# Memory value units between the output projection's units, and exponentials of the memory attention kept in PSUM

## The edit

Five of the eight value units are put between the output projection's units, the other three stay behind it; the order of the fetched weights follows. The norm's sum, with its matmul, comes behind all eight value units, and ScalarE's Ln and Exp for it behind five of its eight value evictions. VectorE scales five value units inside the loop that adds the residual. In the attention ScalarE writes the exponentials back into the scores' PSUM bank, VectorE scales them from there into SBUF, and a scores bank is free for TensorE when its scaling is done and not when its exponential is.

```diff
--- before.py
+++ after.py
@@ -53,6 +53,10 @@
 for _n in range(8):
     FETCH[UNIT["a_q"] + 2 * _n] = UNIT["a_q"] + _n
     FETCH[UNIT["a_q"] + 2 * _n + 1] = UNIT["a_v"] + _n
+OUT_AT, MEM_V_AT = (0, 1, 3, 5, 7, 9, 11, 12), (2, 4, 6, 8, 10, 13, 14, 15)
+for _n in range(8):
+    FETCH[UNIT["out"] + OUT_AT[_n]] = UNIT["out"] + _n
+    FETCH[UNIT["out"] + MEM_V_AT[_n]] = UNIT["mem_v"] + _n
 
 
 CONSTS = [("ones", 128), ("scalars", 8), ("ident", 128), ("bd_ones", 128), ("rope_a", 128), ("rope_i", 128),
@@ -307,6 +311,7 @@
                   "oab": range(18, 26), "mlp1": range(40, 48), "c": range(48, 56), "oc": range(8, 16),
                   "mlp2": range(40, 48)}
         ORDER = {"oab": (4, 5, 6, 7, 0, 1, 2, 3), "out": (4, 5, 6, 7, 0, 1, 2, 3)}
+        MV_BANK = (7, 4, 7, 4, 7, 0, 1, 2)
         MEM_LOW = (0, 1, 8, 9, 10, 14, 31, 36)
 
         def k_order(x):
@@ -639,18 +644,21 @@
             act.preload_act_table_set("natural_log")
             act.preload_act_table_set("natural_log")
             split_residual(N_MEM, "mem", lambda k: vec("norm_mem", k, k + 1), RL, ACC)
-            rstd(N_MEM, "eps1")
-            for m in range(8):
+
+            def mem_tokens_ev(m):
                 act.wait_ge(sems["vt_tr"], VT["mem"] + m + 1)
                 f(MV[:, :, tile(m)], PB[5 + m % 2][:, 0:MEM].rearrange("p (t n) -> p t n", t=2), ACT.Copy).then_inc(*A.inc("ev_act"))
+            for m in range(5):
+                mem_tokens_ev(m)
+            rstd(N_MEM, "eps1")
+            for m in range(5, 8):
+                mem_tokens_ev(m)
             steps = STEPS["mem"]
             b = BASE["mem"]
             for i in range(len(steps) + PIPE):
                 if i < len(steps):
                     act.wait_ge(sems["sc_max"], b + i + 1)
-                    if i >= 2:
-                        act.wait_ge(sems["tr_mm"], b + i - 1)
-                    f(MPR[:, i % 2, 0:MEM], PB[4 + i % 2][:, 0:MEM], ACT.Exp, bias=nmax(i), accum_out=psum_of(i))\
+                    f(PB[4 + i % 2][:, 0:MEM], PB[4 + i % 2][:, 0:MEM], ACT.Exp, bias=nmax(i), accum_out=psum_of(i))\
                         .then_inc(*A.inc("sc_exp"))
                 if 2 <= i < len(steps) + 2:
                     tr_evac("mem", i - 2, 2)
@@ -932,13 +940,15 @@
             def rd(out, in_, op, negate=False):
                 return dve.tensor_reduce(out, in_, AX.X, op, negate=negate)
 
-            def split_residual(n, unit, bank, x, w, sq, acc, per=1):
+            def split_residual(n, unit, bank, x, w, sq, acc, per=1, at=None, between=None):
 
                 base = SPLIT_NO[x] * KT
                 for k in range(KT + 1):
                     if k < KT:
-                        dve.wait_ge(sems["w_used"], UNIT[unit] + per * (k + 1))
+                        dve.wait_ge(sems["w_used"], UNIT[unit] + (per * (k + 1) if at is None else at[k] + 1))
                         tt(H[:, k, :], H[:, k, :], PB[bank(k)][:, :], ALU.add).then_inc(*D.inc("norm_h"))
+                    if between is not None:
+                        between(k)
                     if k:
                         dve.wait_ge(sems["x_hi"], base + k)
                         stt(x_lo(x, k - 1), H[:, k - 1, :], w(k - 1), x_hi(x, k - 1).bitcast(F32), ALU.mult, ALU.subtract)\
@@ -1203,8 +1213,8 @@
 
             def mem_value(m):
 
-                dve.wait_ge(sems["w_used"], UNIT["mem_v"] + m + 1)
-                tt(MV[:, :, tile(m)], PB[m % 4][:, 0:MEM].rearrange("p (t n) -> p t n", t=2), RSS.rearrange("p (t n) -> p t n", t=2),
+                dve.wait_ge(sems["w_used"], UNIT["out"] + MEM_V_AT[m] + 1)
+                tt(MV[:, :, tile(m)], PB[MV_BANK[m]][:, 0:MEM].rearrange("p (t n) -> p t n", t=2), RSS.rearrange("p (t n) -> p t n", t=2),
                    ALU.mult).then_inc(*D.inc("vt_ev"))
 
             def mem_query(m):
@@ -1236,8 +1246,9 @@
             mem_key(7)
             for k in range(4):
                 rest("out", k, 4 + k)
-            split_residual(N_MEM, "out", lambda k: k % 4, "mem", lambda k: vec("norm_mem", k, k + 1), RL, ACC)
-            for m in range(8):
+            split_residual(N_MEM, "out", lambda k: k % 4, "mem", lambda k: vec("norm_mem", k, k + 1), RL, ACC, at=OUT_AT,
+                           between=lambda k: mem_value(k - 2) if 2 <= k < 7 else None)
+            for m in range(5, 8):
                 mem_value(m)
             mem_query(0)
             mem_query(1)
@@ -1251,7 +1262,9 @@
                     dve.wait_ge(sems["sc_exp"], EXPB["mem"] + j + 1)
                     dve.reciprocal(recip(j), psum_of(j)).then_inc(*D.inc())
                     dve.wait_ge(*D.latest)
-                    ts(MPR[:, j % 2, 0:MEM], MPR[:, j % 2, 0:MEM], recip(j), None, ALU.mult).then_inc(*D.inc("prob"))
+                    if j >= 2:
+                        dve.wait_ge(sems["tr_mm"], BASE["mem"] + j - 1)
+                    ts(MPR[:, j % 2, 0:MEM], PB[4 + j % 2][:, 0:MEM], recip(j), None, ALU.mult).then_inc(*D.inc("prob"))
                 if i % 2 and i < 12:
                     mem_query(2 + i // 2)
                 j = i - PIPE - 1
@@ -2021,15 +2034,23 @@
             for m in range(3, 8):
                 mem_key(m)
             evb = 26
-            project(8, 0, "norm_h", "out", first="unit", evbase=RES[N_MEM])
-            for m in range(9):
-                if m < 8:
-                    project(1, m, "vt_ev", "src", first=False, width=MEM, evbase=VT["mem"] + m)
-                if m == 0:
-                    take(4)
-                    norm_sum(N_MEM)
-                if m:
-                    to_tokens(5 + (m - 1) % 2, lambda t: MV[:, t, tile(m - 1)], VT["mem"] + m - 1, evb + m, 2)
+
+            def mem_tokens(m):
+                to_tokens(5 + m % 2, lambda t: MV[:, t, tile(m)], VT["mem"] + m, evb + m + 1, 2)
+            for i in range(16):
+                if i in OUT_AT:
+                    k = OUT_AT.index(i)
+                    project(1, k % 4, "norm_h", "out", first=False if k else "unit", evbase=RES[N_MEM] + k)
+                else:
+                    m = MEM_V_AT.index(i)
+                    project(1, MV_BANK[m], "vt_ev", "src", first=False, width=MEM, evbase=VT["mem"] + m, banks=8)
+                    if m == 5 or m == 6:
+                        mem_tokens(2 * m - 10)
+                        mem_tokens(2 * m - 9)
+            mem_tokens(4)
+            norm_sum(N_MEM)
+            for m in range(5, 8):
+                mem_tokens(m)
             project(2, 6, "mq_ev", "mem", first="unit", banks=8)
             steps = STEPS["mem"]
             b0 = BASE["mem"]
@@ -2045,7 +2066,7 @@
                         last = mm(PB[b][:, 0:MEM], MQ[:, 2 * h + j, tile(t)], MK[:, 2 * h + j, :], start=j == 0, stop=j == 1)
                         if j:
                             last.then_inc(*T.inc("sc_mm"))
-                    free[b] = ("sc_exp", EXPB["mem"] + i + 1)
+                    free[b] = ("prob", b0 + i + 1)
                 if 2 <= i < len(steps) + 2:
                     j = i - 2
                     pe.wait_ge(sems["prob"], b0 + j + 1)
```

## The program it belongs to

```python
h = h + jnp.concatenate([y_rwkv, y_diff], axis=-1) @ w_out[l]
h = h + memory_cross_attn(rms_norm(h, norm_mem_w[l]), rms_norm(mem, norm_src_w[l]),
                          w_mq[l], w_mk[l], w_mv[l], w_mo[l])

def memory_cross_attn(hn, memn, w_mq, w_mk, w_mv, w_mo):
    q = (hn @ w_mq).reshape(B, S, MEM_HEADS, MEM_HEAD_DIM)      # 512 x 4 x 256
    k = (memn @ w_mk).reshape(B, M, MEM_HEADS, MEM_HEAD_DIM)    # 256 x 4 x 256
    v = (memn @ w_mv).reshape(B, M, MEM_HEADS, MEM_HEAD_DIM)
    s = jnp.einsum("bshd,bmhd->bhsm", q, k).astype(jnp.float32) * (MEM_HEAD_DIM ** -0.5)
    pr = jax.nn.softmax(s, axis=-1).astype(v.dtype)
    o = jnp.einsum("bhsm,bmhd->bshd", pr, v).reshape(B, S, D_MODEL)
    return o @ w_mo
```

## The kernel as it stood

| what | value |
|---|---|
| median of 3 executions | 2301.01 us (2300.11 to 2304.34) |
| profiled execution, its own time | 2298.75 us |
| its span | 2296.9 us |
| TensorE busy | 2155.3 us, 94% |
| VectorE / ScalarE / GpSimd busy | 46% / 26% / 52% |
| mean granted clock of TensorE | 0.978 |
| granted clock, 425 to 467 us / 467 to 502 us | 0.88 / 1.00 |
| from one output unit's addition to the next (431.85, 437.29) | 5.44 us |
| from one value unit's scaling to the next (477.73, 481.23) | 3.50 us |
| GpSimd, rounding and subtraction of a unit, means | 1087 and 2546 ns |

### Profiler output for the unedited kernel

How to read it: one execution, slowest core, us unless ns; L and a number is a source line. 1 busy time by engine, 2 the same in 40 slices (tenths; PEclk the granted TensorE clock), 3 DMA queues, 4 the chain that set the end, 5 groups by cost and what they waited for, 6 DMA issues and landing times.

```text
span 2296.9 us, 31733 instructions
## 1 busy us (share of the span) xinstructions
PE 2155.3 (94%) x13158; PEld 1741.5 (76%) x13158; DVE 1051.4 (46%) x1452; ACT 598.6 (26%) x1185; POOL 1191.5 (52%) x660
## 2 busy tenths in 40 slices
PE   6998788898999999998997999999999989999999
PEld 4775676777888888875676788888877768888887
DVE  6886555714532032466997542023335665320320
ACT  2234433212321021212334321012135552210210
POOL 4661005562566676652442366666654435666665
PEclk9999999899999999998998999999999999999999
DMA  5321002231233333221221133333322212333332
GB/s 192 92 74 37 3 23 66 92 92 47 74 93 99 95 97 100 93 83 37 65 65 37 46 93 96 96 99 93 101 78 69 62 42 80 92 101 93 100 93 90
DMA packets 49658, 182.58 MB, mean 79 GB/s; under 512 B 5504, under 2 KB 5632, under 8 KB 49280
## 3 DMA queue, kind: packets, MB, share of 16 engines
q1 hardware_dynamic: 49248, 179.10, 25.3%
q10 hardware_dynamic: 288, 1.77, 0.2%
HBM read 178.75 MB, written 2.10 MB: 79 GB/s over the span
## 4 chain that ended last, share of the span: by engine, by line
PE 83%; DVE 10%; ACT 3%; issue 3%; POOL 1%; DMA 0%; ACTq 0%; DVEq 0%; SPq 0%; POOLq 0%
PE PB L1614 23%; PE PB L1615 23%; PE PB L1617 23%; PE PB L1578 10%; DVE AR L899 5%; ACT AR L418 2%; PE PB L1671 2%; PE PB L1581 2%; DVE AR L902 1%; DVE HN L902 1%; DVE SM L1377 1%; DVE AR L1380 1%; POOL WL L409 1%; DVE AR L906 1%; PE PB L1596 1%
## 5 line engine op out<-in xcount | busy, mean ns | idle before, releaser
L1615 PE MATMUL PB<-AR_r,WL 128*128 128x512 f32 (+1 forms) x2520 | 967.8, 386 | 0.0
L407 POOL TENSOR_SCALAR WH<-W 128x1024 fp32r<-128x1024 f32 x328 | 356.4, 1087 | 1067.5 <-PE PB L1617 776.3
L409 POOL TENSOR_TENSOR WL<-W,WH 128x1024 fp32r<-128x1024 f32 x328 | 835.2, 2546 | 27.3
L1617 PE MATMUL PB<-AR_r,WH 128*128 128x512 f32 (+1 forms) x2520 | 610.0, 384 | 0.0
L1615 PEld LDWEIGHTS PB<-AR_r,WL 128*128 128x128 f32 x2520 | 476.6, 189 | 98.2 <-issue 5.5
L1617 PEld LDWEIGHTS PB<-AR_r,WH 128*128 128x128 f32 x2520 | 466.5, 188 | 93.5
L1614 PE MATMUL PB<-AR_r,WH 128*128 128x512 f32 (+1 forms) x1304 | 494.6, 383 | 4.7 <-POOL WL L409 4.7
L1614 PE MATMUL PB<-HN_r,WH 128*128 128x512 f32 x1216 | 487.8, 401 | 0.6 <-POOL WL L409 0.4
L418 ACT ACTIVATE AR<-AR 128x512 f32<-128x512 f32 (+4 forms) x278 | 161.4, 617 | 753.4 <-DVE AR L902 666.9
L1578 PE MATMUL PB<-AR 64*64 64x64 f32 (+5 forms) x4736 | 264.5, 255 | 45.0 <-issue 12.5
L902 DVE SCALAR_TENSOR_TENSOR AR<-PB,AR 128x512 f32<-128x512 f32 (+3 forms) x153 | 99.0, 647 | 417.5 <-PE PB L1617 364.6
(11 more groups left out here) (103 smaller groups left out, 1045.4 us busy)
## 6 DMA issues: line engine op xcount, KB each, us to landing
W<-weights_in SPq DMA_DIRECT2D x328, 512.0 KB, 3.6
C<-constants_in SPq DMA_DIRECT2D x1, 2784.0 KB, 16.5
H<-x_in SPq DMA_DIRECT2D x4, 512.0 KB, 6.7
h_out<-H SPq DMA_DIRECT2D x8, 256.0 KB, 4.6
AR<-mem_in ACTq DMA_DIRECT2D x1, 1024.0 KB, 4.8
V<-vectors_in ACTq DMA_DIRECT2D x1, 703.0 KB, 4.3
C<-constants_in SPq DMA_DIRECT2D x1, 68.0 KB, 3.3
```

The source lines that it names most:

```text
L407: pool.tensor_scalar(WH[:, u % 2, :], w, 1.0, 1.0, ALU.mult, ALU.mult).then_inc(sems["w_round"], 1)
L409: pool.tensor_tensor(WL[:, u % 2, :], w, WH[:, u % 2, :].bitcast(F32), ALU.subtract)\
L1615: pe.matmul(out, ll, rh, start=False, stop=False)
L1617: ins = pe.matmul(out, lhs(k)[0], rhs(k)[0], start=False, stop=stop and k == KT - 1)
```

## On the chip

Run time stayed within half a per cent, down by 0.17%.

| what | before | changed |
|---|---|---|
| median, first comparison (20 executions each) | 2301.9 us | 2297.62 us |
| ratio and its 95% interval | | 0.9983 (0.9975 to 0.9990) |
| median, second comparison (12 and 8 executions) | 2301.8 us | 2296.8 us |
| ratio and its 95% interval | | 0.9981 (0.9971 to 0.9992) |
| profiled execution: its time / span | 2298.75 / 2296.9 us | 2295.61 / 2293.8 us |

The account below looks back on a forecast made before the run. GpSimd's weight splits into two buffers were taken to bound TensorE's projection units. Gains of 1.5 us ahead of the attention and 8.1 in it, together 9.6, gave 2301.0 - 9.6 = 2291.4 us; predicted 2291.5, range 2286 to 2297.5.

Parts of the forecast that it names:

- a scaling from PSUM is spared the wait for GpSimd: Attention: VectorE's scaling takes 2.35 us from SBUF beside GpSimd's split, while an operation reading PSUM takes 0.42 us beside it.
- The attention's sum: Attention: six scalings on the path, three at 1.9 us each and three at 1.0, 0.7 and 0.7, together 8.1 us won.
- a new head's scores wait for the query eviction: Attention, three of six scalings: query eviction and next scores wait behind the scaling, so 1.9 us won at each.
- the last stretch: Attention's last steps without a query unit: TensorE stays the limit; no gain was counted there.
- the other three places: Attention, scalings during which scores run: the bank is now held until the scaling, so 1.0, 0.7 and 0.7 us won.
- 5 x 4.0 us for the value units between the residual units: Output projection: each of five interleaved value units adds one GpSimd split with hand-over, 4.0 us, in all 20.0 us.
- the 1.5 us won: Last residual unit to first query unit, value units included: 36.4 us instead of 37.9, so 1.5 us won.
- The rest up to the query unit's start: After the last residual unit: splits 7.9, value unit 3.0, sum's matmul 1.5, Ln to Exp 2.7, late evictions 1.3 us.
- the strongest way to the other side: TensorE's 3 us wait behind Ln and Exp drops the clock; both query units at half speed, 11 us more, ending at 2302.5.

## Afterwards

### Why the prediction was right in its direction and wrong in its size

**The main cause.** The kernel is faster because the attention won 8.16 us, and by less than that because the stage ahead of it lost 2.07 us. The gain is this: VectorE's scaling of the exponentials no longer waits for GpSimd. Reading SBUF it took 2.35 us beside GpSimd's split of a weight unit and 0.35 us alone; reading PSUM it takes 0.48 us in both cases. Six such scalings stood on the attention's path. With the exponentials kept in PSUM and nothing else changed the kernel took 2292.86 us against 2301.3 and its attention 84.1 us instead of 92.3; with everything changed but the exponentials lying in SBUF, the kernel took 2315.89 us and its attention 101.6. The prediction's step that a scaling from PSUM is spared the wait for GpSimd held. It was told from a row that does not quite carry it: the maximum of 0.42 us from PSUM (505.72) ran beside GpSimd's rounding and was over when the subtraction began (506.11). That the same holds beside the subtraction is shown by the changed kernel's 0.48 us. The Trainium skill, SBUF — State Buffer, section "SBUF: two separate sides", says that VectorE and GpSimd share one pair of ports as a lock, which whichever starts first keeps for its whole instruction, where VectorE's operation is in a mode that uses two ports or has two inputs in SBUF. The trace agrees: in the kernel with the exponentials in SBUF a scaling that began 0.13 us behind GpSimd's subtraction ended at 513.81 us, 0.14 us after it.

**The attention's sum was right by luck.** Forecast were 8.1 us, measured 8.16, but the terms differ. Where a new head's scores wait for the query eviction, 1.9 us each were forecast at three places: 1.9, 3.4 and 0.1 came. The 3.4 holds some 1.5 us of low clock in the kernel before (0.88 in that stretch with TensorE busy for 11.14 us, 1.00 and 9.61 us changed, at the same 54 matmuls), which the sum did not have. The 0.1 belongs to the last stretch, where the prediction said that TensorE stays the limit. It does not. The last steps follow each other in 2.24 us instead of 1.98, as the scores' bank is now held until the scaling: a maximum starts at 563.08, the scaling that follows it on VectorE ends at 564.09, and the scores that waited for it reach the next maximum at 565.32. And the first of these steps waits 0.9 us for a scaling that stands behind two subtractions of VectorE, which read SBUF. In the kernel before they came when GpSimd was done; now the short scaling lets them start inside GpSimd's subtraction (557.43 to 559.78), and they take 1.1 us longer. Before, then changed:

```profile
566.11 1.28 DVE L899 TENSOR_TENSOR AR_r<-AR,AR_r 128x512 fp32r<-128x512 f32 x2
558.57 2.37 DVE L907 TENSOR_TENSOR AR_r<-AR,AR_r 128x512 fp32r<-128x512 f32 x2
```

At the other three places, where the scores run during the scaling, 1.0, 0.7 and 0.7 us were forecast and 0.9, 0.9 and 1.0 came.

**The failed step: 5 x 4.0 us for the value units between the residual units.** The prediction charged one split, 4.0 us, for each of the five, and so had the stage ahead of the attention 1.5 us shorter. The mechanism was right (a value unit takes about 3 us, a split nearly 4, and with two buffers the split cannot be hidden by interleaving), but the term is 21.94 us and not 20.0 (60.02 less 38.08). Five traces with this order have 60.0 to 60.2 us there. One pair takes 9.83 us in the mean and not 4.0 + 5.44. One of them, from two views:

```profile
425.70 0.69 DVE L907 TENSOR_TENSOR H<-H,PB 128x512 f32<-128x512 f32 x1 [8.10 <-PE PB L1630]
429.79 0.47 PE PB L1627
435.55 0.69 DVE L907 TENSOR_TENSOR H<-H,PB 128x512 f32<-128x512 f32 x1 [5.36 <-PE PB L1630]
```

From the addition to the next unit's start 4.09 us (425.70, 429.79), and that unit, as it starts behind a stop and not back to back, is added 5.76 us after its start (429.79, 435.55) instead of in the 5.44 of a steady row. Those 1.9 us more turn the 1.5 us won into 0.5 us lost (38.4 us to the first query unit's start, 37.95 before). The rest up to the query unit's start came out as forecast (16.4 us, measured 16.5), each of its terms within some 0.4 us.

**The second miss: the first query unit's clock.** That TensorE's wait behind Ln and Exp lowers the clock was named as the strongest way to the other side, at 11 us for two query units, and stood at nothing in the sum. It came, for one unit and in part: 7.46 us from start to eviction instead of 5.85, so 1.6 us, at a granted clock of 0.77, after 3.2 us in which TensorE was busy for 0.55. With the norm's sum put behind the last value unit's transposition, and Ln and Exp behind the last value eviction, the wait shrank to 0.35 us, the unit ran at clock 1.00, and 4.6 us of the stage came back (2289.83 us against 2301.3). Together with the pair term the projection's part costs 2.07 us instead of winning 1.5. With the interleaving alone the kernel took 2306.29 us against 2301.3 (0.06% to 0.25% slower).

**From 6.1 us in the stage to 4.3 and 5.0 in the medians.** 8.16 less 2.07 gives 6.1 us, and both traces of the changed kernel show it. The first comparison's interval, 2.3 to 5.8 us, ends just under it, the second's (1.8 to 6.7) holds it. In the second block the granted clock goes back and forth between its levels. Windows of 10 us there, in the kernel before and then in the changed one, at about the same work:

```profile
1030.00:1040.00 10.00, 7.85 (x27) 5.03 (x26) 7.53 (x9) 2.20 (x6) 3.39 (x2) 0.83 0.22 66
1040.00:1050.00 10.00, 8.04 (x32) 4.80 (x32) 5.29 (x6) 2.02 (x5) 3.52 (x2) 1.00 0.08 22
```

```profile
1026.00:1036.00 10.00, 7.86 (x22) 5.06 (x23) 6.48 (x8) 2.19 (x6) 3.38 (x2) 0.70 0.18 52
1036.00:1046.00 10.00, 8.04 (x27) 4.40 (x25) 5.59 (x6) 2.02 (x5) 3.52 (x2) 0.84 0.14 35
```

From the rounding of weight unit 130 to that of unit 160, which these windows lie in, the first profile of the changed kernel is 2.6 us longer than the one of the kernel before, and another execution of the changed kernel 6.1 us. Seven traces of six variants lie between 255.6 and 261.8 us for that stretch, the one of before lowest, so it is not shown whether the change as such makes it slower by one or two us or whether that is scatter. That stays open.

### What to carry to other kernels

Where GpSimd works beside VectorE, count a float32 VectorE operation between SBUF and SBUF that stands on the path up to the end of GpSimd's instruction and not at its own time. Leaving the operand in PSUM cost 0.13 us here and saved 1.9. Then look at which SBUF operation comes next: here two subtractions moved into GpSimd's instruction and took 1.1 us longer. Interleaving short and long units lost 2.1 us by itself here, because a producer with two buffers needs longer for a unit (4 us) than the short one takes (3 us): each short unit cost a whole production, and the long one a fresh start, and the norm's operations had come ahead of the last evictions. So where a table load, Ln and Exp can stand behind the evictions that the next unit needs, put them there: that was worth 4.6 us, and with it the interleaved order reached the first query eviction in 79.5 us, where the kernel before needed 81.9. What that placing is worth without the interleaving was not tested.

### What was not expected of the hardware

A wait of 3.2 us with 0.55 us of work in it was followed by a unit at a mean clock of 0.77, and a stop of 6.0 us, in the kernel before, by 7 us at 0.56. The same idle time, 2.56 us in all, went with a clock of 1.00 in one stretch of the attention before (514.70 to 527.00) and with 0.88 in another (537.60 to 551.30). Such a loss comes on top of the wait itself: with the exponentials in SBUF and the bank held, the attention grew by 17.4 us, 10.3 of them waiting and 7.2 slower work, with the clock at 0.92.
